# A fused attention, mLSTM and feed-forward block on eight cores: a new order in the opening and in the first pass over the tokens

## The diff under test

- Opening: the loads of the five constants (conv taps, gate bias, g_q, g_k, g_ml broadcast) are issued by GpSimd behind the root of the sums of squares instead of at the start; g_mix is loaded from ScalarE's queue instead of SyncE's. VectorE waits for the constants, and scales g_q by g_k, correspondingly later.
- First block of x: it is loaded in three parts (tokens 0 to 255, 256 to 511, 512 to 1023) instead of two (0 to 255, 256 to 1023). VectorE makes the high part of the first one, and TensorE does the six matmuls of its two token tiles grouped by operand, each group as soon as its operand is there.
- End of the first pass: in its last weight slot TensorE goes token tile by token tile, both k of a tile one after the other, instead of all tiles for one k and then for the next. ScalarE's high parts of the next three weight slots move from ahead of the evictions to between them, behind the fourth, fifth and sixth.

The diff, cut to its core; the headings with # name the engine's program:

```diff
-EARLY = 2 * P
+X_CUTS = (0, 2 * P, 4 * P, SEQ)
+FIRST_CUTS = len(X_CUTS) - 1
...
 # TensorE
-            for s in range(4):
-                n = FIRST["va"] + s
-                hi, lo = parts(n)
+            hi, lo = parts(FIRST["va"])
+            early = range(X_CUTS[1] // P)
+            pe.wait_ge(first_hi, 1)
+            pe.wait_ge(first_x, 1)
+            for t in early:
+                pe.matmul(PS[:, t, :], actT_hi[:, 0, t * P:(t + 1) * P], hi[:, 0:BLOCK], start=True, stop=False)
+            pe.wait_ge(first_lo, 1)
+            for t in early:
+                pe.matmul(PS[:, t, :], actT_hi[:, 0, t * P:(t + 1) * P], lo[:, 0:BLOCK], start=False, stop=False)
+            pe.wait_ge(act_lo, 1)
+            for t in early:
+                pe.matmul(PS[:, t, :], actT_lo[:, 0, t * P:(t + 1) * P], hi[:, 0:BLOCK], start=False, stop=False)
+
+            def first_pass(s, i, t):
...
+                pe.matmul(PS[:, t, :], actT_hi[:, k, tok], hi[:, cols], start=k == 0, stop=False)
+                pe.matmul(PS[:, t, :], actT_hi[:, k, tok], lo[:, cols], start=False, stop=False)
+                return pe.matmul(PS[:, t, :], actT_lo[:, k, tok], hi[:, cols], start=False, stop=k == KT - 1)
+
+            for c in range(1, FIRST_CUTS):
+                pe.wait_ge(act_lo, c + 1)
+                for t in range(X_CUTS[c] // P, X_CUTS[c + 1] // P):
+                    first_pass(0, 0, t)
+            for s in range(3):
+                wait_split(pe, FIRST["va"] + s)
+                for i in range(1 if s == 0 else 0, 2):
+                    pe.wait_ge(act_lo, FIRST_CUTS + 2 * s + i)
+                    for t in range(TT):
+                        last = first_pass(s, i, t)
+                last.then_inc(slot_used, 1)
+            wait_split(pe, FIRST["va"] + 3)
+            pe.wait_ge(act_lo, FIRST_CUTS + KT - 1)
+            for t in range(TT):
                 for i in range(2):
-                    k = 2 * s + i
...
-                    for t in range(TT):
-                        pe.wait_ge(act_lo, 1 if k == 0 and t < EARLY // P else k + 2)
...
+                    last = first_pass(3, i, t)
+                last.then_inc(pass_mm, 1)
...
 # ScalarE
+            act.dma_start(g_mix_col[:], g_mix).then_inc(gains_in, 16)
...
-            x_hi(0, slice(0, EARLY), xT_first)
-            x_hi(0, slice(EARLY, SEQ), xT_in[0])
+            for c in range(1, FIRST_CUTS):
+                x_hi(0, slice(X_CUTS[c], X_CUTS[c + 1]), xT_part[c])
...
-            for n in range(4, 7):
-                split_hi(n)
             act.wait_ge(rstd_set, 1)
...
                 act.wait_ge(pass_mm, t + 1)
                 act.activation(va[:, :, t, :], PS[:, t, :].rearrange("p (h d) -> p h d", h=FOX_HEADS), ACT.Copy,
                                scale=stat[:, 2, t:t + 1]).then_inc(evac, 1)
+                if 3 <= t < 6:
+                    split_hi(FIRST["kb"] + t - 3)
...
 # VectorE
+            early = slice(0, X_CUTS[1])
+            dve.wait_ge(gains_in, 16)
+            dve.wait_ge(xT_part[0], 16)
+            dve.tensor_scalar(actT_hi[:, 0, early], xT[:, 0, early], g_mix_col[:, 0:1], None, ALU.mult).then_inc(first_x, 1)
             dve.wait_ge(first_hi, 1)
             dve.tensor_tensor(parts(0)[1][:, 0:BLOCK], raw(0)[:, 0:BLOCK], parts(0)[0][:, 0:BLOCK].bitcast(F32),
                               ALU.subtract).then_inc(first_lo, 1)
-            dve.wait_ge(gains_in, 16)
-            x_lo(0, slice(0, EARLY))
-            x_lo(0, slice(EARLY, SEQ))
+            dve.wait_ge(first_x, 1)
+            x_lo(0, early)
+            for c in range(1, FIRST_CUTS):
+                dve.wait_ge(act_hi, c)
+                x_lo(0, slice(X_CUTS[c], X_CUTS[c + 1]))
...
 # GpSimd: the five constants' loads moved behind the pass's statistics
-            pool.wait_ge(cols_set, 2)
-            for dst, src in ((taps[:], taps_in), (gate_bias[:], gate_bias_in), (g_q_col[0:FOX_DIM, :], g_q),
-                             (g_k_col[:], g_k), (g_ml_bc[:], g_ml.partition_broadcast(P))):
-                pool.dma_start(dst, src).then_inc(consts_in, 16)
-
             lo(*unit("va"))
...
             pool.wait_ge(rooted, 1)
             pool.memset(kb[:, :, 0:PAST], 0.0).then_inc(kb_edge, 1)
+            pool.wait_ge(cols_set, 2)
+            for dst, src in ((taps[:], taps_in), (gate_bias[:], gate_bias_in), (g_q_col[0:FOX_DIM, :], g_q),
+                             (g_k_col[:], g_k), (g_ml_bc[:], g_ml.partition_broadcast(P))):
+                pool.dma_start(dst, src).then_inc(consts_in, 16)
             lo(*unit("kb"))
...
 # SyncE
-            sp.dma_start(xT[:, 0, 0:EARLY], x_by_dim[:, 0, 0:EARLY]).then_inc(xT_first, 16)
-            sp.dma_start(g_mix_col[:], g_mix).then_inc(gains_in, 16)
-            sp.dma_start(xT[:, 0, EARLY:], x_by_dim[:, 0, EARLY:]).then_inc(xT_in[0], 16)
+            for c in range(FIRST_CUTS):
+                tok = slice(X_CUTS[c], X_CUTS[c + 1])
+                sp.dma_start(xT[:, 0, tok], x_by_dim[:, 0, tok]).then_inc(xT_part[c], 16)
```

More of the change, by code:

```diff
@@ L348, in hybrid_block @@
         xT_in = [sem(f"xT_in{k}") for k in range(KT)]
-        xT_first, w_first, first_hi, first_lo = sem("xT_first"), sem("w_first"), sem("first_hi"), sem("first_lo")
+        xT_part = [sem(f"xT_part{i}") for i in range(FIRST_CUTS)]
+        w_first, first_hi, first_lo, first_x = sem("w_first"), sem("first_hi"), sem("first_lo"), sem("first_x")
         gains_in, gates_in, real_in, consts_in = sem("gains_in"), sem("gates_in"), sem("real_in"), sem("consts_in")
@@ L469, in _ @@
             keep_warm(9)
-            for s in range(4):
-                n = FIRST["va"] + s
-                hi, lo = parts(n)
-                for i in range(2):
-                    k = 2 * s + i
[L475 to L479, removed]
-                    for t in range(TT):
-                        pe.wait_ge(act_lo, 1 if k == 0 and t < EARLY // P else k + 2)
[L482 to L489, removed]
+            hi, lo = parts(FIRST["va"])
@@ new lines, in first_pass @@
+            def first_pass(s, i, t):
+                hi, lo = parts(FIRST["va"] + s)
+                k = 2 * s + i
+                cols = slice(i * BLOCK, (i + 1) * BLOCK)
+                tok = slice(t * P, (t + 1) * P)
+                pe.matmul(PS[:, t, :], actT_hi[:, k, tok], hi[:, cols], start=k == 0, stop=False)
+                pe.matmul(PS[:, t, :], actT_hi[:, k, tok], lo[:, cols], start=False, stop=False)
+                return pe.matmul(PS[:, t, :], actT_lo[:, k, tok], hi[:, cols], start=False, stop=k == KT - 1)
@@ L1139, in x_lo @@
             def x_lo(k, tok):
-                part = k + 1 if k or tok.start else 0
-                dve.wait_ge(act_hi, part + 1)
                 dve.scalar_tensor_tensor(actT_lo[:, k, tok], xT[:, k % X_RING, tok], g_mix_col[:, k:k + 1],
                                          actT_hi[:, k, tok].bitcast(F32), ALU.mult, ALU.subtract).then_inc(act_lo, 1)
+            early = slice(0, X_CUTS[1])
+            dve.wait_ge(gains_in, 16)
+            dve.wait_ge(xT_part[0], 16)
+            dve.tensor_scalar(actT_hi[:, 0, early], xT[:, 0, early], g_mix_col[:, 0:1], None, ALU.mult).then_inc(first_x, 1)
             dve.wait_ge(first_hi, 1)
@@ L1155, in _ @@
             for k in range(1, KT):
+                dve.wait_ge(act_hi, FIRST_CUTS - 1 + k)
                 x_lo(k, slice(0, SEQ))
@@ L1177, in _ @@
             lo(*unit("kb"))
-            dve.wait_ge(consts_in, 16 * 5)
-            dve.scalar_tensor_tensor(g_q_col[0:FOX_DIM, :], g_q_col[0:FOX_DIM, :], FOX_DIM ** -0.5, g_k_col[:],
-                                     ALU.mult, ALU.mult).then_inc(cols_set, 1)
             dve.wait_ge(rstd_mm, 1)
@@ L1198, in _ @@
             dve.wait_ge(z_set, 2)
+            dve.wait_ge(consts_in, 16 * 5)
             dve.wait_ge(z_lo_in, 16 * len(LO_ROWS))
@@ L1231, in _ @@
                                      ALU.mult, ALU.mult).then_inc(gate_v, 1)
+            dve.scalar_tensor_tensor(g_q_col[0:FOX_DIM, :], g_q_col[0:FOX_DIM, :], FOX_DIM ** -0.5, g_k_col[:],
+                                     ALU.mult, ALU.mult).then_inc(cols_set, 1)
             lo(*unit("ka", 0, 3))
@@ L1602, in _ @@
                                pattern=[[1, P]], channel_multiplier=-1).then_inc(const_set, 1)
-            pool.wait_ge(cols_set, 2)
-            for dst, src in ((taps[:], taps_in), (gate_bias[:], gate_bias_in), (g_q_col[0:FOX_DIM, :], g_q),
-                             (g_k_col[:], g_k), (g_ml_bc[:], g_ml.partition_broadcast(P))):
-                pool.dma_start(dst, src).then_inc(consts_in, 16)
             lo(*unit("va"))
-            pool.wait_ge(act_lo, KT + 1)
+            pool.wait_ge(act_lo, FIRST_CUTS + KT - 1)
             own_tok = slice(OWN * P, SEQ)
@@ L1688, in _ @@
                 if k >= X_RING:
-                    sp.wait_ge(act_lo, k - X_RING + 2)
+                    sp.wait_ge(act_lo, FIRST_CUTS + k - X_RING)
```

## The computation

```python
def hybrid_mixer(x, ...):
    h = rms_norm(x, g_mix)
    proj = h @ w_in                  # 1024 tokens x 1024, split into qa ka va fa qb kb vb ib fb ob ga gb
    qa, ka = rms_norm(qa, g_q_fox), rms_norm(ka, g_k_fox)          # 8 heads of 64
    ya = fox_attention(qa, ka, va, log_sigmoid(fa + b_fox_f))      # causal softmax with a forget gate
    qb, kb = split(causal_conv_silu(concat(qb, kb), conv_w, conv_b))
    hb = mlstm_chunkwise(qb, kb, vb, ib + b_i, log_sigmoid(fb + b_f))   # 4 heads of 128
    yb = head_layer_norm(hb, g_mlstm_h) * sigmoid(ob)
    return (sigmoid(ga) * (ya @ w_fox_out) + sigmoid(gb) * (yb @ w_mlstm_out)) @ w_o

x = x + hybrid_mixer(x, ...)
x = x + (silu(h2 @ w_gate) * (h2 @ w_up)) @ w_down       # h2 = rms_norm(x, g_ffn), 2816 hidden
```

## Baseline

| | before |
|---|---|
| time, median of 3 runs | 452.66 us (450.43 to 456.62) |
| the profiled execution, span of its slowest core | 451.5 us |
| spans of the eight cores in it | 447.5 to 451.5 us |
| busy: TensorE, VectorE, ScalarE, GpSimd | 420.2, 287.1, 229.5, 178.8 us |
| granted TensorE clock, mean of the slowest core | 0.950 |
| moved by DMA | 77.45 MB, mean 172 GB/s |

### One profiled run, no edit

The page is one execution under the profiler, slowest core; times in us unless marked ns, Lnnn a source line. Parts: engine busy times, 40 slices in busy tenths (PEclk is TensorE's granted clock), DMA queues, the critical chain, the costliest instruction groups (busy, mean ns, idle before and its releaser), DMA issues.

```text
span 451.5 us, 5177 instructions; the slowest of 8 cores (447.5 to 451.5 us)
## 1 busy us (share of the span) xinstructions
PE 420.2 (93%) x2035; PEld 347.6 (77%) x2035; DVE 287.1 (64%) x292; ACT 229.5 (51%) x265; POOL 178.8 (40%) x97
## 2 busy tenths in 40 slices
PE   5999899999999999999889999979589769999997
PEld 4788678888888888888678899957367548888895
DVE  2460522916994148831988864597989987876861
ACT  4466715400213423316867772458459727676750
POOL 4060221011021109870856342545826815445440
PEclk9999989999999999999999999979999968888888
DMA  7999630021112165010674558388677789998001
GB/s 192 275 293 305 195 135 6 2 93 48 46 46 66 39 212 197 2 46 23 215 248 167 187 187 237 154 310 284 228 236 276 279 281 322 334 340 308 0 1 46
DMA packets 22144, 77.45 MB, mean 172 GB/s; under 512 B 2756, under 2 KB 3156, under 8 KB 22120
## 3 DMA queue, kind: packets, MB, share of 16 engines
q1 hardware_dynamic: 21816, 76.77, 51.4%
q0 software_dynamic: 304, 0.35, 0.7%
HBM read 76.52 MB, written 0.52 MB: 171 GB/s over the span
## 4 chain that ended last, share of the span: by engine, by line
PE 68%; DVE 17%; DMA 8%; SPq 3%; ACT 2%; issue 2%; DVEq 0%; ACTq 0%
DVE W_lo L405 7%; PE PS L424 6%; PE PS L426 6%; PE PS L425 6%; DMA W_raw<-w_slots 4%; PE PS L682 4%; PE PS L684 4%; PE PS L683 4%; PE PS L802 3%; PE PS L803 3%; PE PS L804 3%; PE PS L439 3%; PE PS L437 3%; DMA xT<-x_by_dim 3%; PE PS L438 3%; PE PS L613 2%
## 5 line engine op out<-in xcount | busy, mean ns | idle before, releaser
L405 POOL TENSOR_TENSOR W_lo<-W_raw,W_hi 128x1024 fp32r<-128x1024 f32 x58 | 152.2, 2631 | 185.7 <-ACT W_hi L875 185.7
L875 ACT ACTIVATE W_hi<-W_raw 128x1024 fp32r<-128x1024 f32 x121 | 125.3, 1056 | 103.3 <-PE PS L684 21.1
L405 DVE TENSOR_TENSOR W_lo<-W_raw,W_hi 128x1024 fp32r<-128x1024 f32 x63 | 108.7, 1753 | 49.9 <-ACT W_hi L875 49.8
L424 PE MATMUL PS<-W_hi,actT_hi 128*128 128x512 f32 x128 | 49.9, 390 | 0.0
L426 PE MATMUL PS<-W_hi,actT_lo 128*128 128x512 f32 x128 | 49.8, 389 | 0.0
L425 PE MATMUL PS<-W_lo,actT_hi 128*128 128x512 f32 x128 | 49.8, 389 | 0.0
L802 PE MATMUL PS<-W_hi,h_hi 128*128 128x512 f32 (+1 forms) x96 | 38.9, 406 | 1.5 <-DVE W_lo L405 1.5
L804 PE MATMUL PS<-W_hi,h_lo 128*128 128x512 f32 (+1 forms) x96 | 38.1, 396 | 0.0
L803 PE MATMUL PS<-W_lo,h_hi 128*128 128x512 f32 (+1 forms) x96 | 38.0, 396 | 0.0
L483 PE MATMUL PS<-W_hi,actT_hi 128*128 128x512 f32 x64 | 25.2, 394 | 4.4 <-DVE actT_lo L1143 4.4
L424 PEld LDWEIGHTS PS<-W_hi,actT_hi 128*128 128x128 f32 x128 | 24.0, 188 | 5.7 <-issue 0.8
(11 more groups left out here) (251 smaller groups left out, 790.4 us busy)
## 6 DMA issues: line engine op xcount, KB each, us to landing
W_raw<-w_slots SPq DMA_DIRECT2D x125, 512.0 KB, 5.7
X<-x SPq DMA_DIRECT2D x8, 512.0 KB, 11.9
xT<-x_by_dim SPq DMA_DIRECT2D x7, 512.0 KB, 10.8
W_raw<-w_slots SPq DMA_DIRECT2D x2, 256.0 KB, 4.7
g_ffn_bc<-g_ffn SPq DMA_DIRECT2D x1, 512.0 KB, 4.9
x_own<-x SPq DMA_DIRECT2D x1, 512.0 KB, 7.0
G_raw<-w_gates SPq DMA_DIRECT2D x1, 448.0 KB, 8.0
xT<-x_by_dim SPq DMA_DIRECT2D x1, 384.0 KB, 6.5
```

The lines of the kernel that those rows point to most:

```text
L405: return engine.tensor_tensor(lo, raw(n), hi.bitcast(F32), ALU.subtract)
L424: pe.matmul(PS[:, t, :], actT_hi[:, k, tok], hi[:, cols], start=k == 0, stop=False)
L875: act.activation(parts(n)[0], raw(n), ACT.Copy).then_inc(hi_set, 1)
```

## Timing with the edit

New time over old: 0.9929, so faster.

| | before | changed |
|---|---|---|
| median of 21 runs each | 453.27 us | 451.11 us |
| ratio, 95% interval | | 0.9929 (0.9901 to 0.9958), 3.2 us of 453.27 |
| profiled execution: time; slowest core; cores | span 451.5 us; 447.5 to 451.5 us | 451.11 us; span 449.3 us; 438.9 to 449.3 us |
| last matmul of the first pass starts, mean of 8 cores | 52.89 us | 52.85 us |
| from there to the gate rows' first weight load, mean | 2.50 us | 0.92 us |

A forecast was written before the change was run, and what follows sets the result against it. TensorE was taken as the busiest engine, the end moving only by idle time given back up to the gate rows' matmuls. Gains of 1.3 + 1.9 + 1.3 = 4.5 us took 452.66 to 448.2 us, range 445.2 to 451.8.

The forecast's parts named there:

- the three terms: Gains forecast up to the kb pass: opening 1.3, pass end 1.9 and clock 1.3 us, sum 4.5 us.
- The pass's end: End of first pass: banks finish token by token, TensorE's waits of 1.37 and 0.57 us shrink to 0.3; 1.9 us gained.
- The opening: First pass's start: the five constants' transfers, 2.6 us of queue time, leave the saturated stretch; 1.3 us gained.
- TensorE's last opening stall: In the opening, said to end at 21.18 us on the low part of x's third block, which waited for x's transfer.
- such a wait only moves: Opening: shortening the halt before the first block's remainder alone only moves the wait to the third block, set by bytes.
- The clock: Gate rows: 33 matmuls at granted clock 0.83 take 9.10 us, would need 7.4 with little idle ahead; 1.3 us gained.
- What is won there should reach the end.: Behind the gate rows' matmuls TensorE runs without a gap to 200 us, so earlier gains should reach the kernel's end.

## Review

### Why the prediction held, and where its reasons did not

The time came out near the forecast, a ratio of 0.9929 or 3.2 us gained for a forecast of 4.5, and within the range. The terms behind the sum were mixed, and that the total came so near is in part luck: up to the kb pass the three terms together measured 1.8 and 2.6 us in two profiles of the change. "Mean core" below is the mean span of a kernel's cores over its runs; each has an error of 0.2 to 0.4 us. The change took it from 446.2 or 446.4 us, on two chips, to 443.3.

**The main cause.** ScalarE no longer keeps TensorE waiting at the end of the first pass: from the pass's last matmul to the gate rows' first weight load it took 2.50 us in the mean of eight cores before and 0.92 us after, which is four matmuls and no wait. Both halves of the change have a share in it. With the end of the pass alone changed, that way took 1.23 us and the mean core gained 1.6 of the 3.0 us; where it stayed longest, 2.1 us, the root of the squares of x came late and no weight was waited for; with the splits of the kb weights put back ahead of the evictions in the changed kernel, the gain shrank by 1.4 us (error 0.5), since ScalarE then stands up to 4.9 us before a weight that isn't there and evicts all eight banks after it (4.72 us), whatever order TensorE takes; and with the opening alone changed, the old end needed only 1.27 us, because what the evictions wait for came earlier: the root at 42.8 instead of 44.6 us, the first kb split at 46.1 instead of 47.6.

**The pass's end, forecast at 1.9 us, measured 1.6.** The mechanism was right: banks free one by one, the evictions' queue gone. The term was sized from the slowest core, where TensorE stood idle for 1.94 us and the way took 3.5 us; the other cores had 0 to 2.5 us of idle time.

**The opening, forecast at 1.3 us earlier for TensorE, measured 0.0 and 0.8 in two profiles.** This is the step that failed. It read "TensorE's last opening stall" off the slowest core's third block of x, and took the transfers of the five constants, 2.6 us of the DMA engines' time there, as what held that block up. That stall was this core's alone, 1 of 8; the others' last one was for the rest of the first block or for the second. The 2.6 us were this core's as well: six of the eight had 0.9 to 1.1 us for the same bytes. The second block was taken up at 11.2 to 11.7 us in the mean of eight cores in every kernel, with the constants early or late. TensorE did start the first block 1.1 us earlier (5.2 for 6.3 us, and 5.5 in the second profile) and finished it earlier, and then 0.9 to 4.6 us passed between its last matmul's start and the second block's first. The prediction said that such a wait only moves, but sent it to the third block; it went to the second. The pass's last matmul stood at 52.89 us before and at 52.85 and 52.05 in two profiles of the change. What the five constants' late loads brought is elsewhere: moved late and nothing else changed, they let all blocks from the third on, the root and the kb weights come 1.2 to 2.1 us earlier and the mean core gain 1.1 us; in the changed kernel, where the evictions no longer wait for those weights, putting them back at the start cost 0.6 us (error 0.4).

**The clock, forecast at 1.3 us, measured 0.2 at the gate rows.** The half-clock stretch at the gate rows was on two of eight cores before. From the gate's first weight load to the kb pass these took 8.8 and 8.3 us, the others 7.3 to 7.4, and all took 7.4 after: 0.2 us in the mean, though the slowest core before did get the 1.3 us. In the opening little changed: there, 19 matmuls of the eight cores ran at 0.43 us before, 26 and 13 in the two profiles of the change. In the first of these, three cores dropped to half clock at 14 to 16 us, behind the new wait for x's second block, seven matmuls or so at 0.43 instead of 0.23 us, up to 1.4 us on each; before, three other cores had four to ten such matmuls in x's first block.

**"What is won there should reach the end."** In the mean core it did (3.0 us). But the slowest of eight cores is picked by more than the first pass. In the changed kernel one core started the kb pass at 61.8 us, in the middle of the field, and ended at 448.0, the second slowest, because it lost 5.8 us between 164 and 178 us; the last section shows to what. The profiles account for 1.8 and 2.6 us up to the kb pass, and the runs for 3.0. At 353 us, ahead of the stretch in which the profiles' clocks differ, the eight cores' mean stood 1.9 and 3.5 us ahead of the kernel before. The rest isn't settled: the scatter of single profiles is as large, and how often a core meets that later loss may differ between kernels (two of eight cores in the kernel before, two or three in four kernels with a part of the change, one in each profile of the whole change, none in it with the constants' loads put back early), which wasn't tested. For the same reason the shares of opening and end stay rough: by spans the end adds 1.6 us alone and 0.7 on top of the opening, the opening 2.4 alone and 1.5 on top of the end, each with an error of about 0.4.

### What to carry to other kernels

When a stage runs on eight cores and the slowest counts, read the wait that you mean to remove on all of them: the slowest core's last stall was there on one core only, as was the 4.3% share of the constants' queue, and bringing that block in earlier moved the pass's last matmul by 0.0 and 0.8 us in the mean. An engine that both empties buffers and prepares the next stage's inputs should not stand before an input in flight while buffers are full; putting the preparations between the evictions was worth 1.4 us (error 0.5), and without it the matmuls' new order brought nothing that could be measured. Starting an engine earlier pays only if its next operand comes earlier too; here it found a longer gap.

### What the runs showed of the hardware

One collision costs some cores about 6 us and isn't of the change's making; the kernel before has it too, on two cores of its profile. In the changed kernel, VectorE's twelve small steps of the convolution (line 1325) took 9.09 us on core 2 and 3.23 us on core 6; GpSimd's work at that time stands under each.

Core 2:

```profile
164.39 9.09 DVE L1325 SCALAR_TENSOR_TENSOR qb_acc<-qb_raw,taps,qb_acc 128x128 f32<-128x128 f32 x12
```

```profile
164.21 2.52 POOL L407 TENSOR_TENSOR W_lo<-W_raw,W_hi 128x1024 fp32r<-128x1024 f32 x1 [0.40 <-ACT W_hi L896]
168.29 2.42 POOL L407 TENSOR_TENSOR W_lo<-W_raw,W_hi 128x1024 fp32r<-128x1024 f32 x1 [1.55 <-ACT W_hi L896]
170.68 2.13 POOL L1672 TENSOR_TENSOR k_sq_t<-ka 128x512 f32<-128x512 f32 x2
```

Core 6:

```profile
166.41 3.23 DVE L1325 SCALAR_TENSOR_TENSOR qb_acc<-qb_raw,taps,qb_acc 128x128 f32<-128x128 f32 x12
```

```profile
167.41 7.84 POOL L407 TENSOR_TENSOR W_lo<-W_raw,W_hi 128x1024 fp32r<-128x1024 f32 x2 [1.47 <-ACT W_hi L896]
```

The steps' durations on core 2, and what TensorE then waited for:

```profile
L1325 DVE SCALAR_TENSOR_TENSOR qb_acc<-qb_raw,taps,qb_acc x12: 337/343/2493, 164.4 to 173.1; 128x128 f32<-128x128 f32 x12
```

```profile
174.42 0.47 PE L426 MATMUL PS<-W_hi,actT_hi 128*128 128x512 f32 x1 [3.88 <-DVE em_col L1350]
```

A step that takes 0.34 us took 2.49 us when it met a GpSimd subtraction, about as long as that subtraction runs (2.52 us), and ended with it; four of the twelve steps were caught so, one by each GpSimd instruction above. On core 6 the steps ran at their full rate and it was GpSimd whose two subtractions lasted 7.84 us instead of 4.9. On core 2 TensorE then waited 3.88 us and fell to half clock, 5.8 us in all from the own-token products to the end of the vb pass (63.5 for 57.8 us). In all eight profiles a core has none, one or four of the convolution's sixteen steps (these twelve and the four ahead of them) caught, that is lasting over 0.5 us, and a wait of TensorE of over 3 us stands there only where it is four. The slowest core of this profile, 6, isn't one of those; it started the kb pass last, at 64.0 us. The Trainium skill, "SBUF — State Buffer", section "SBUF: two separate sides", describes the port pair that the two engines share as a lock rather than as shared bandwidth, which goes for a VectorE instruction with two SBUF inputs against a GpSimd one that reads SBUF, and says that the first to start holds it for its whole instruction; both engines' rows agree with that, with 2.49 for 0.34 us on one side.

The load of g_mix landed 3.4 us after its issue in the mean of eight cores, from ScalarE's queue as from SyncE's; it was issued at 0.74 instead of 1.65 us. The Trainium skill, "DMA: Bandwidth & Descriptors", section "Issuing engines are not separate DMA queues", says that another issuing engine saves the issue alone, and these numbers agree.
